# Two groups of conditioning matmuls move from between output projection and experts: one into the attention, one behind the experts

## The diff under test

Group 1 follows group 0 in the attention, with a unit (one load, four matmuls) every 1.75 steps in place of one every 3 steps for group 0 alone. Group 2 is computed around the last expert, as group 3 was, and group 3 behind it, before the even layer. The experts' ring begins in places that are free when the output projection ends. Buffers, waits and the branch for overflow follow.

```diff
@@ attention
-            for u in range(5, 8):
+            for u in range(5, 8 * NEARLY):
                 early_fetch(p, u)
...
-                elif s - 2 in EARLY_STEP and EARLY_STEP[s - 2] == 7:
-                    ada_rows(p, 0)
+                elif s - 1 in EARLY_STEP and EARLY_STEP[s - 1] % 8 == 7:
+                    ada_rows(p, EARLY_STEP[s - 1] // 8)
@@ conditioning
-        NADA = 8
-        ADA_AT = [((64, 72), (80, 88), (168, 120), (112, 136))[i % 4] for i in range(NADA)]
-        ADA_AFTER = {i: i - 4 for i in range(4, NADA)}
-        TAIL_AT = (144, 160, 112, 104, 72, 78, 84, 90)
+        NEARLY = 2
+        TAIL_AT = (160, 64, 72, 104, 144, 128, 80, 86) + (144, 126, 132, 138, 40, 46, 52, 184)
+        SPLIT_TAIL, TAIL_HALVES = 8, (144, 163)
...
-        EARLY_STEP = {3 * u + 3: u for u in range(8)}
+        EARLY_STEP = {3 + u * 7 // 4: u for u in range(8 * NEARLY)}
...
         def ada_sync(p):
             p.wait_ge(*on_pe.at("sum", 1, 2))
-            bias_sync(p, 1)
             p.e.dma_start(G2R, A["norm2_g"].broadcast_to([128, 1024])).then_inc(*g2_in.up())
             norm2_sync(p)
-            for i in range(NADA):
-                ada_fetch(p, i)
...
-        def ada_tensor(p, i0, i1):
-
-            for i in range(i0, i1):
-                g, k = 1 + i // 4, i % 4
...
@@ norm, routing, experts
-            ada_tensor(p, 0, 4)
...
-        RING, UPPER = [128, 96, 144, 160, 112, 104, 64, 72, 80, 88], [120, 136, 152, 168]
+        RING, UPPER = [112, 96, 160, 64, 72, 104, 144, 128, 80, 88], [120, 136, 152, 168]
...
-        UPPER_FREE = {152: (ada_out, 3), 168: (ada_pe, 6), 120: (ada_pe, 6), 136: (ada_pe, 7)}
+        UPPER_FREE = {152: (ada_out, 7), 168: (wo_pe, 7, 1), 120: (wo_pe, 7, 1), 136: (n2_pe, "logits", 1)}
...
         def experts_sync(p):
-            first = {0: [n2_pe.at("logits", 1)], 1: [wo_pe.at(7, 1)], 2: [n2_pe.at("logits", 1)], 3: [wo_pe.at(7, 1)], 4: [ada_pe.at(7)],
-                     5: [h2_rest_out.at(7), n2_pe.at("t", 1, 7)], 6: [ada_pe.at(4)], 7: [ada_pe.at(4)], 8: [ada_pe.at(5)],
-                     9: [ada_pe.at(5)]}
+            first = {0: [wo_pe.at(7, 1)], 6: [n2_pe.at("logits", 1)], 5: [h2_rest_out.at(7), n2_pe.at("t", 1, 7)]}
...
-            p.wait_ge(*ada_pe.at(NADA - 1))
+            p.wait_ge(*n2_pe.at("logits", 1))
             p.e.memset(XGB[1], 0.0).then_inc(*moe_pool.up(1))
...
-            ada_tensor(p, NADA - 1, NADA)
...
-                    tail_tensor(p, range(4))
+                    tail_tensor(p, range(6))
                     turn_hidden_tensor(p, e)
                     nC.turn_tensor(p, 0, CTX_ORDER[0:4], order=TURN_BANKS)
                 down_tensor(p, e)
-            tail_tensor(p, range(4, 8))
+            tail_tensor(p, range(6, 8))
@@ behind the experts
         def even_ahead_sync(p):
             last = {RING[i % len(RING)]: i for i in range(len(pieces))}
-            for m in range(4):
+            for m in range(6):
                 p.wait_ge(*WE.free.get(last[TAIL_AT[m]], moe_pe.at("x", 0, 1)))
                 tail_fetch(p, m)
-                if m == 0:
-                    bias_sync(p, 2)
+            p.wait_ge(*moe_pe.at("y", NMB - 2, 1, 1))
+            bias_sync(p, 2)
             p.wait_ge(*moe_pe.at("gu", NMB - 1, 1, 1))
-            for m in range(4, 8):
-                p.wait_ge(*WE.free.get(last[72], moe_pe.at("x", 0, 1)))
+            for m in range(6, 8):
                 tail_fetch(p, m)
-            p.wait_ge(*ada_pe.at("tail", 3))
+            p.wait_ge(*ada_pe.at("tail", 5))
             WV.fetch(p, 1)
             p.wait_ge(*moe_pe.at("y", NMB - 1, 0, 1))
             WV.fetch(p, 0)
+            p.wait_ge(*moe_pe.at("y", NMB - 1, 1, 1))
+            p.wait_ge(*y_out[0].at(NMB - 2))
+            for m in range(8, 16):
+                tail_fetch(p, m)
...
+            p.wait_ge(*ada_pe.at("tail", 15))
             nL.center_vector(p, 0)
             nL.norm_vector(p, 0)
...
             context_tensor(p)
+            tail_tensor(p, range(8, 16))
             overflow(p, "tensor", overflow_tensor)
```

More of the change, by code:

```diff
@@ L1347, in out_squares_scalar @@
             j0, j1 = GROUPS[t]
-            p.wait_ge(*ada_pe.at("early", 7))
+            p.wait_ge(*ada_pe.at("early", 8 * NEARLY - 1))
             if half:
@@ L1362, in out_rsqrt @@
             j0, j1 = GROUPS[t]
-            ada_written(p, (0,))
+            ada_written(p, range(NEARLY))
             p.wait_ge(*on_pe.at("sum", half, t))
@@ L1468, in build @@
         cnd = small(16)
-        SCPS, BIAS = [mem(kb, [8, 32]) for kb in (156, 192.5, 166)], [mem(kb, [384], p=16) for kb in (157, 193.5, 150)]
-        ARW = [mem(kb, [384]) for kb in (158.5, 184.5, 186, 54)]
-        NADA = 8
-        ADA_AT = [((64, 72), (80, 88), (168, 120), (112, 136))[i % 4] for i in range(NADA)]
-        ADA_AFTER = {i: i - 4 for i in range(4, NADA)}
-        TAIL_AT = (144, 160, 112, 104, 72, 78, 84, 90)
+        SCPS, BIAS = [mem(kb, [8, 32]) for kb in (156, 192.5, 166)], [mem(kb, [384], p=16) for kb in (157, 193.5, 190)]
+        ARW = [mem(kb, [384]) for kb in (158.5, 158.5, 58, 120)]
+        NEARLY = 2
+        TAIL_AT = (160, 64, 72, 104, 144, 128, 80, 86) + (144, 126, 132, 138, 40, 46, 52, 184)
+        SPLIT_TAIL, TAIL_HALVES = 8, (144, 163)
         EARLY = [mem(kb, [1536]) for kb in (144, 150)]
-        EARLY_STEP = {3 * u + 3: u for u in range(8)}
+        EARLY_STEP = {3 + u * 7 // 4: u for u in range(8 * NEARLY)}
+        early_in = [load("early0_in"), load("early1_in")]
         cond_in, bias_in, ada_out, ada_rest_out = load("cond_in"), load("ada_bias_in"), load("ada_out"), load("ada_rest_out")
-        tail_in = [slot_in[kb] for kb in (144, 160, 112, 104, 72, 64, 80, 88)]
-        early_in = [load("early0_in"), load("early1_in")]
+        tail_in = [slot_in[kb] for kb in (160, 64, 72, 104, 144, 128, 80, 88)]  + \
+            [slot_in[kb] for kb in (144, 160, 112, 96, 64, 72, 128)] + early_in[0:1]
         ada_pe, ada_act, ada_dve, ada_pool_ = sig("ada_pe"), sig("ada_act"), sig("ada_dve"), sig("ada_pool")
@@ L1486, in cond_pool @@
             p.e.memset(SCPS[0], 0.0).then_inc(*ada_pool_.up("zero", 0))
-        def ada_pool(p):
-            p.wait_ge(*on_pe.at("sum", 1, 2))
-            p.e.memset(SCPS[1], 0.0).then_inc(*ada_pool_.up("zero", 1))
         def cond_scalar(p):
@@ L1500, in cond_vector @@
             p.e.tensor_tensor(s0, s0, cnd.rearrange("p (m c) -> p c m", m=2), MUL).then_inc(*ada_dve.up("silu"))
-        def ada_silu(p):
-            p.wait_ge(*ada_pool_.at("zero", 1))
-            p.e.activation(SCPS[1][:, :, 0:2], cnd.rearrange("p (m c) -> p c m", m=2), ACT.Silu).then_inc(*ada_act.up("silu"))
         def bias_sync(p, n):
@@ L1515, in early_fetch @@
                 p.wait_ge(*ada_pe.at("early", u - 2))
-            p.e.dma_start(EARLY[u % 2], A["ada_w_2"][0].rearrange("(p c) n -> p c n", c=8)[:, u, 0:1536]).then_inc(*early_in[u % 2].up(u))
+            g, c = u // 8, u % 8
+            p.e.dma_start(EARLY[u % 2], A["ada_w_2"][0].rearrange("(p c) n -> p c n", c=8)[:, c, 1536 * g:1536 * g + 1536]
+                          ).then_inc(*early_in[u % 2].up(u))
         def ada_bias(p, ps, g, b):
@@ L1524, in early_tensor @@
         def early_tensor(p, u):
-            ps = PB.ps("ada", 0) if u else take_bank(p, 7, "ada", 0)
-            if u == 0:
+            g, c = u // 8, u % 8
+            ps = PB.ps("ada", g) if c else take_bank(p, 7, "ada", g)
+            if c == 0:
                 p.wait_ge(*ada_dve.at("silu"))
-                ada_bias(p, ps, 0, 0)
+                ada_bias(p, ps, g, 0)
             p.wait_ge(*early_in[u % 2].at(u))
             for j in range(4):
-                last = mm(p, ps[32 * j:32 * j + 32, 0:384], SCPS[0][:, u, :], EARLY[u % 2][:, 384 * j:384 * j + 384], False, u == 7)
+                last = mm(p, ps[32 * j:32 * j + 32, 0:384], SCPS[0][:, c, :], EARLY[u % 2][:, 384 * j:384 * j + 384], False, c == 7)
@@ L1533, in early_tensor @@
             last.then_inc(*ada_pe.up("early", u))
-        def ada_slot(i):
-            return slot_in[{168: 104}.get(ADA_AT[i][0], ADA_AT[i][0])]
-        def ada_fetch(p, i):
-            g, k = 1 + i // 4, i % 4
[L1541 to L1550, removed]
@@ L1552, in ada_sync @@
         def ada_sync(p):
             p.wait_ge(*on_pe.at("sum", 1, 2))
-            bias_sync(p, 1)
             p.e.dma_start(G2R, A["norm2_g"].broadcast_to([128, 1024])).then_inc(*g2_in.up())
             norm2_sync(p)
-            for i in range(NADA):
-                ada_fetch(p, i)
         def tail_fetch(p, m):
-            p.e.dma_start(mem(TAIL_AT[m], [1536]), A["ada_w_2"][1].rearrange("(p c) n -> p c n", c=8)[:, m, 1536:3072]
-                          ).then_inc(*tail_in[m].up("tail", m))
+            g, c = m // 8, m % 8
@@ new lines, in tail_fetch, with tail_part @@
+            src = A["ada_w_2"][1].rearrange("(p c) n -> p c n", c=8)[:, c, 1536 * g:1536 * g + 1536]
+            if m == SPLIT_TAIL:
```

(44 more changed lines are left out.)

## What the kernel has to compute

```python
def reference(...):
    x = first_block(x, ...)      # norm, projections, attention beside two mixers,
                                 # output norm and w_out, norm, router,
                                 # mixture of 32 experts (gate, up, down)
    return second_block(x, ...)  # layer 0 (even) and layer 1 (odd)

def second_block(x, c, ctx, c_ctx, ada_w, ada_b, ...):
    for l in range(2):
        shift, scale, gate = ada_mod(c, ada_w[l], ada_b[l])      # silu(c) @ ada_w[l] + ada_b[l]: 1024 -> 3 x 1024
        h_lat = modulate(x, shift, scale)
        if l % 2 == 0:
            shift_c, scale_c, gate_c = ada_mod(c_ctx, ada_w[l], ada_b[l])
            h_ctx = modulate(ctx, shift_c, scale_c)
            y_lat, _ = even_mixer(h_lat, h_ctx, ...)
        else:
            y_lat = odd_mixer(h_lat, ...)
        x = layer_norm(ALPHA * x + gate * y_lat)
```

## The kernel as it stood

| | us |
|---|---|
| median of 3 runs (2291.18 to 2294.06) | 2293.7 |
| profiled execution | 2287.9 |
| its span | 2286.1 |
| TensorE busy (94%) | 2155.8 |
| VectorE busy (59%) | 1344.8 |
| ScalarE busy (45%) | 1019.5 |

### Profiler output for the unedited kernel

How to read it: one execution, slowest core, us unless ns; L and a number is a source line. 1 busy time by engine, 2 the same in 40 slices (tenths; PEclk the granted TensorE clock), 3 DMA queues, 4 the chain that set the end, 5 groups by cost and what they waited for, 6 DMA issues and landing times.

```text
span 2286.1 us, 26430 instructions
## 1 busy us (share of the span) xinstructions
PE 2155.8 (94%) x10529; PEld 1543.1 (67%) x10529; DVE 1344.8 (59%) x1783; ACT 1019.5 (45%) x1507; POOL 363.7 (16%) x263
## 2 busy tenths in 40 slices
PE   7999999899999998999879999998999999999998
PEld 6877755675576566565468777754555477788886
DVE  5787277554867457465482255567666566533485
ACT  4265366521566456455453234355545524402231
POOL 2000012000111010010100000012565633000014
PEclk9999999999899999999989999999999999999999
DMA  4111030216999999999862001130010122211141
GB/s 131 56 54 39 29 129 29 74 50 262 390 417 420 416 412 388 415 397 401 331 214 80 32 28 29 47 118 1 1 38 19 45 103 74 77 56 37 40 164 63
DMA packets 105919, 348.77 MB, mean 153 GB/s; under 512 B 21977, under 2 KB 54770, under 8 KB 79809
## 3 DMA queue, kind: packets, MB, share of 16 engines
q1 hardware_dynamic: 95072, 321.72, 36.7%
q0 software_dynamic: 9504, 21.08, 2.4%
q10 hardware_dynamic: 1216, 4.24, 0.5%
HBM read 323.23 MB, written 34.26 MB: 156 GB/s over the span
## 4 chain that ended last, share of the span: by engine, by line
PE 74%; DVE 10%; DMA 8%; ACT 5%; issue 2%; POOL 0%; SPq 0%; DVEq 0%; ACTq 0%; POOLq 0%
PE psm L236 71%; DMA mem<-in_exp_w_up_dram 3%; DMA mem<-in_exp_w_gate_dram 2%; DVE mem L1043 1%; DMA mem<-in_ada_w_dram 1%; PE psm L1173 1%; ACT mem L1255 1%; DVE r L350 1%; PE psm L2088 1%; PE psm L527 1%; DMA mem<-in_odd_w_out_dram 1%; ACT mem L1209 1%; DVE mem L3303 1%; DVE small L429 0%; DVE small L430 0%
## 5 line engine op out<-in xcount | busy, mean ns | idle before, releaser
L236 PE MATMUL psm<-r,r 128*128 128x512 f32 (+4 forms) x6463 | 1530.6, 394 | 61.9 <-DVE r L394 10.8
L236 PEld LDWEIGHTS psm<-r,r 128*128 128x128 f32 (+2 forms) x6463 | 1186.4, 190 | 391.6 <-issue 78.2
L236 PE MATMUL psm<-mem 128*64 128x512 f32 (+10 forms) x2918 | 484.7, 449 | 14.7 <-DMA mem<-in_ada_w_dram 6.7
L236 PEld LDWEIGHTS psm<-mem 128*64 128x64 f32 (+5 forms) x2918 | 214.4, 153 | 220.1 <-issue 173.4
L394 DVE TENSOR_TENSOR r<-mem,r 128x1024 fp32r<-128x1024 f32 x228 | 268.9, 1223 | 157.8 <-ACT r L385 155.2
L385 ACT ACTIVATE r<-mem 128x1024 fp32r<-128x1024 f32 x228 | 227.8, 1054 | 79.7 <-DMA mem<-in_exp_w_gate_dram 30.6
L3825 POOL TENSOR_TENSOR mem<-mem 128x1024 f32<-128x1024 f32 x63 | 153.3, 2433 | 137.4 <-ACT mem L3777 81.7
L3777 ACT ACTIVATE mem<-psm 128x512 f32<-128x512 f32 x160 | 94.4, 596 | 125.5 <-PE psm L236 118.7
L350 DVE TENSOR_TENSOR r<-mem,r 128x1024 fp32r<-128x1024 f32 (+2 forms) x72 | 76.9, 1110 | 87.2 <-ACT r L341 86.8
L3602 DVE TENSOR_REDUCE small<-psm 128x1 f32<-128x1024 f32 x64 | 78.1, 1220 | 66.7 <-PE psm L236 66.6
L1303 DVE TENSOR_TENSOR_SCAN mem<-mem,small 128x128 f32<-128x128 f32 (+7 forms) x64 | 83.7, 1356 | 24.3 <-POOL mem L1319 20.2
(11 more groups left out here) (382 smaller groups left out, 1750.2 us busy)
## 6 DMA issues: line engine op xcount, KB each, us to landing
mem<-in_exp_w_gate_dram SPq DMA_DIRECT2D x64, 1024.0 KB, 16.5
mem<-in_exp_w_up_dram SPq DMA_DIRECT2D x64, 1024.0 KB, 16.8
mem<-in_exp_w_down_dram SPq DMA_DIRECT2D x64, 1024.0 KB, 17.3
mem<-in_ada_w_dram SPq DMA_DIRECT2D x32, 768.0 KB, 8.8
mem<-in_odd_w_in_dram SPq DMA_DIRECT2D x10, 1024.0 KB, 5.5
mem<-in_x_dram SPq DMA_DIRECT2D x16, 512.0 KB, 6.5
mem<-in_w_in_dram SPq DMA_DIRECT2D x8, 1024.0 KB, 5.3
mem<-y2d SPq DMA_DIRECT2D x8, 1024.0 KB, 6.5
```

The costliest lines, as they stand in the source:

```text
L236: return p.e.matmul(o, l, r, start=start, stop=stop, skip_group_check=True)
```

## Timing with the edit

Slower: a run takes 0.71% more time than it did.

The changed kernel takes 2307.92 us (2306.29 to 2310.28, four runs) against 2292.44 us for the kernel before (2289.59 to 2294.06, four runs). The ratio is 1.0071, with a 95% interval of 1.0056 to 1.0087: slower by 15.5 us, where 2287 us had been forecast. The profiled execution took 2306.29 us, its span is 2304.4 us.

A forecast was written before the change was run, and what follows sets the result against it. TensorE was taken to set the pace in the attention and, jointly with weight transfers, in the experts. Experts -17, attention +6 and behind the last expert +4 sum to -7 us, so 2287 us, range 2275 to 2298.

The forecast's parts named there:

- the relief of the transfers shortens the experts by 17 us: Expert stage: with 12.6 MB, 30 us of transfer, gone from the queue before it, the experts end 17 us sooner.
- the rest 11 us: Start of the experts: with the 10 MB ring full by about 565, transfers pause some 11 us until products free a place.
- TensorE loses about 13 us of conditioning work in front of the experts: Between output projection and experts: about 13 us of conditioning matmuls leave TensorE, helping it follow the earlier weights.
- that turn of rows to come 5 us sooner: Start of the experts: the transpose at 577.63 that waited 2.55 us for VectorE comes some 5 us sooner.
- The cost in the attention: Attention: one moved group's 64 matmuls take 5.7 us, with the bias 6.5, counted as plus 6 us.
- 4 us behind the experts: Behind the last expert: rows and even weights queue behind the other group's 6.3 MB of loads, plus 4 us.
- the matmuls fit into the idle time: Before the even layer: the late group's matmuls fit into TensorE's 9.16 us idle before 1162.78.
- The strongest way to the other side: Late group wholly on the chain, plus 15 us; experts gain only 10, attention costs 6: 2305 us; slower had chance 0.22.

## Afterwards

### Why the prediction was wrong

**The main cause.** The change took two groups of small conditioning matmuls, with 12.6 MB of weights, out of a gap in which they cost about 4 us, and put them where they cost about 18. With the bias rows of the first late group fetched early, the loads of the second late group cut to a sixteenth, and the group in the attention cut to 8 columns, all at once, the changed kernel took 2290.2 us in place of 2307.9, the time of before (2292.2). Step by step in the two traces, the attention grew by 4.6 us, the stretch ahead of the last expert's hidden rows by 11.3 (from its last up product to their turn it took 24.2 us, where it had been 12.9), and the stretch from there to the even layer by 5.8; the gap and the experts gave back only 1.9 and 1.4 us.

**That the relief of the transfers shortens the experts by 17 us was the step that failed.** The reasoning was that the DMA engines are at a share of 1.01 while TensorE is idle for 27 us, so 12.6 MB less at the front should shorten the stage. The ring of weights holds 10 MB, and from its eleventh piece on a request waits for a product of TensorE. In the changed kernel the ring was requested in full by 559, and the next request went out at 590.3, when the first products had freed a place; in the kernel before that request went out at 586.4, although the conditioning weights had gone first. So by 640 both had moved nearly the same expert weights: from 540 on the changed kernel had moved 36 x 310 + 24 x 127 + 40 x 341 kB/us, which is 27.8 MB, and the kernel before 40 MB, of which 12.6 were conditioning. I had allowed the rest 11 us, and it swallowed nearly the whole 30. The two runs that test it agree: with the first request in the changed kernel moved 33 us later the experts took 518.0 us from the second turn of rows (the second block of rows transposed on TensorE) to the last up product, and with the conditioning weights cut to a sixteenth in the kernel before they took 519.9; the changed kernel has 518.9, the kernel before 520.3. Five variants of the changed kernel with its early ring have 516.5 to 517.2, so that 1.4 to 3.8 us of the 17 arrived; the late request has 2.3 of them as well, so the early ring is hardly what brings them, and what does is open. A high DMA share with an idle TensorE said that the middle of the stage waits for transfers, and the trace bears that out: of TensorE's waits from 700 to 1114 in the kernel before only 0.5 us end with a load, but the work of VectorE and ScalarE that ends the others follows in the chain of waits on weight loads of 14 to 21 us. It did not say that bytes taken from the front would reach the middle. Between them lie 100 us, from 600 to 700, in which TensorE is busy without a break in both kernels, and so sets when places come free.

**That TensorE loses about 13 us of conditioning work in front of the experts was read from the wrong side.** The matmuls were busy time, but in the shadow of the routing on VectorE. With them gone TensorE waited 7.96 us for VectorE before the placing matmuls, and the turn of the rows waited 5.53 us for it in place of 2.55. Counted from the transposes of the normed rows to the second turn in the experts the change gained 1.9 us. With the two groups' loads cut to a sixteenth and their matmuls to 8 columns where they stood in the kernel before, the gain was 4.0 us (2288.7 us, ratio 0.9983, interval 0.9974 to 0.9993); no run gained more from their removal. I also expected that turn of rows to come 5 us sooner; relative to the attention's end it came 1.5 us sooner (581.50 - 577.63 = 3.9 us later, with 5.4 us lost before), and its wait for VectorE grew; the routing there was hardly faster for having TensorE free.

**The cost in the attention was right.** Plus 6 us was forecast for group 1, as its own time on TensorE; the stretch grew by 4.6 us, and with the group's matmuls at 8 columns it fell back to 209.8 us from 214.0 and the time by 5.6 us.

**The last expert's wait was left out.** This is the second step that failed: the prediction counted 4 us behind the experts, and had no term for the moved matmuls around the last expert, which cost 11.3 us. Two more units now stand ahead of the turn of the hidden rows, and the bias that the first of them needs was moved in the queue from behind the first load to behind the sixth. It is 24 KB, and landed 16.7 us after it was asked for; in the kernel before it took 17.6 us too, but was asked for 12.9 us earlier, and TensorE waited 0.41 us for it where it now waits 10.29. That is 9.9 of the 11.3 us; the rest is the longer work behind it (8.2 us from the bias matmuls to the turn, in place of 6.7). Fetched behind the third load, the bias landed after 14.2 us and left a wait of 4.25; that took 6.9 us off the 24.2 in the trace, and 4.1 off the median, which is not clear of the noise. The Trainium skill, "DMA: Bandwidth & Descriptors", section "Queues, rings and completion order", says that each DMA engine consumes the descriptors of one issuer's ring in order; the trace agrees, as the small load took about as long as the eight 768 KB loads around it (15.9 us in the median).

TensorE then began slowly. It was granted 0.59 of its full clock on average between 1130 and 1140, after 0.98 us of work in the ten before, and the eight records of the bias matmuls took 1.50 us where they took 0.85 in the kernel before, which had been busy 7.88 of 10 us at a granted 1.00. With the bias fetched behind the third load they took 1.50 us too, after a wait of 4.25 us; with the three edits at once they took 0.85 after a wait of 4.44. So the length of the wait alone does not set it.

**Behind the experts 4 us was near in size, and the mechanism right.** The loads of group 3, 6.3 MB, go ahead of the combination. The forecast was plus 4 us, as the rows and the even weights queue behind them. The step from the turn of the hidden rows to the even layer grew by 5.8 us, the load of the combination took 11.81 us and the scatter before it 9.86 us. With a sixteenth of those bytes the scatter took 5.1 us, the step fell from 42.5 to 35.1 us and the time by 6.7 us. That the matmuls fit into the idle time was true only as long as the loads were later: with the loads gone, they and the write of their rows set the begin of the even layer.

The strongest way to the other side, a group of loads behind the experts wholly on the chain at 15 us and a gain of 10 in the experts, had an end of 2305 us. That it lies near the 2307.9 measured is luck: behind the experts it was 5.8 us and not 15, in the experts 1.4 and not 10, and the 11.3 us of the last expert were in no term of it.

### What to carry to other kernels

Before moving work out of a gap, ask what ends the gap: if the next step waits for another engine anyway, the work there is nearly free, and in a stretch that its own engine paces it pays its full time. A relief of the transfers reaches a later stage only if there is room for the bytes that come early; find the first request that waits for a consumer, and compare its time before and after, not the DMA share. When loads are added to a queue, ask for the small one that is needed first ahead of them: here 24 KB took 14 to 18 us to land, as the large loads around it did, so the time at which it is asked for decides.

### What the runs showed of the hardware

The four matmuls of a conditioning unit, each 32 columns of weights wide and writing its own 32 output partitions, cost what one costs: a stretch with 36 records took 4.44 us, and the same stretch with 30 records, with three of one unit's four matmuls left out, took 4.42 us. Leaving three of four out of a group changed nothing (2305.8 us, interval of the ratio overlapping that of the changed kernel), and leaving out the columns of all of them took 5.6 us off. The Trainium skill, "TensorE: Matmul & The Clock Gate", section "Part 3: Packing small matmuls — row/col tiling", says that matmuls at different tile positions run at once in the array; the trace agrees. To take such matmuls away in an experiment, cut their columns and not their number.

The busy share of the DMA engines stayed at 1.00 to 1.01 from 700 to 1110 us in every run, whether they had rested before the experts or not, and the stage's length, from its second turn to the last up product, stayed within 516.5 to 520.3 us.
